# A hybrid decoder trunk on eight cores: all inverse merges ahead of the delta-rule recursion, and the recursion under the attention's projections

## The edit

The inverses of all units are merged ahead of the first unit, many heads in one instruction (16 heads and units at the first level, 8 at the second), in place in `amat`; GpSimd clears the lower blocks instead of building a matrix per unit. The 32x32 blocks are written out contiguously and read back transposed, the factor straight into `amat`. The planner weaves these merges and the recursion of the first seven units between the `aq` and `av` jobs, the eighth (core's own last) and the sample unit between `q`, attention, `z` and `gate` jobs. The recursion leaves the four `dense` banks for the `work` banks; the `dense` banks are handed out in turn in the order of use. The `a` steps are 4.5 us of fill apart instead of 7.0, the fill ahead of the blocks is 8.5 us instead of 5.0, and the decay columns start two jobs earlier in two steps (`cols_x`, `cols_y`). `z` and `gate` tiles are copied out of PSUM raw, and SiLU and sigmoid are applied later to whole tensors (`zfin`, `gfin`). Durations in the planner's table were also changed.

```diff
-A_NS, RC_NS, DIST_NS, TAIL_NS, FILL_LATE, SCORES_LATE = 7000, 3500, 9000, 900, 0, 400
+A_NS, BLOCK_NS, RC_NS, DIST_NS, FILL_LATE, GATES_KEPT = 4500, 8500, 10000, 6000, 250, 3
+MERGES = [("m0z", 0), ("m0z", 1), ("m0r", 0), ("m0r", 1), ("m1z", 0), ("m1z", 1), ("m1r", 0), ("m1r", 1),
+          ("m1z", 2), ("m1z", 3), ("m1r", 2), ("m1r", 3), ("a8i",), ("a8z",), ("a8r",)]
+NBANK = 4
...
+def banks_taken(ev):
+
+    kind = ev[0]
+    if kind == "part":
+        return [(f"emptied_{EMPTIED[ev[1]][0]}", EMPTIED[ev[1]][1])] if ev[2] == 0 else []
+    if kind in ("scores", "pt"):
+        return [({"scores": "s_read", "pt": "pt_made"}[kind], 4 * ev[1] + ev[2] + 1)]
+    if kind in ("scores_s", "pt_s"):
+        return [({"scores_s": "ss_read", "pt_s": "pts_made"}[kind], ev[1] + 1)]
+    if kind == "l2q":
+        return [("l2q_root", ev[1] + 1)]
+    if kind == "qk":
+        return [("egr_made", ev[1] - LASTU + 1), ("qkd_made", ev[1] - LASTU + 1)]
+    if kind == "qkt":
+        return [("qk_turned", ev[1] - LASTU + 1)]
+    return []
...
-    k2, k3, k4 = (job_no("kv", j) for j in (2, 3, 4))
-    for at_job, evs in ((k2 + 1, (("cols_turn",), ("cols_x",))), (k3, (("cols",),)), (k4, (("grow",),))):
+    k2, k3 = (job_no("kv", j) for j in (2, 3))
+    for at_job, evs in ((k2 - 1, (("cols_turn",), ("cols_x",))), (k2, (("cols_y",),)), (k2 + 2, (("cols",),)), (k3 + 1, (("grow",),))):
         run_to(at_job)
         order += evs
-    run_to(job_no("kv", NH, True) + 2)
-
-    ak = job_no("ak", 0)
+    run_to(job_no("kv", NH) + 2)
+
     for u in range(NU):
         order.append(("a", u))
-        fill(A_NS, job_no("ak", 2))
+        fill(A_NS, job_no("ak", 4))
     order.append(("scales",))
-    fill(5000, job_no("ak", 4))
+    fill(BLOCK_NS, job_no("ak", 5))
     for i in range(SUB + 9):
         order.append(("block", i))
         fill(500 + 4.4 * i * i if i < SUB else 2700, job_no("aq", 2))
-    window = job_no("q", 0)
-    run_to(window)
-    stop = job_no("br_a", 0)
-
-
-
-    recursion = [(x, u) for u in range(NU) for x in ("kv", "ks", "vn", "kd")]
-    inverses = []
-    for u in range(NU):
-        inverses += [("rinit", u)] + [(x, u, l) for l in range(levels(u)) for x in ("z", "rz")]
-        inverses += [("qk", u), ("qkt", u)] if u >= LASTU else []
-    norms = [("l2sq",)] + [("l2q", p) for p in range(2)]
-    plan = Plan()
-    while recursion or inverses:
-        queries_left = todo[at[0]][0] <= job_no("q", NH - 1)
-        if norms and recursion and recursion[0][0] == "kv" and not queries_left:
-            recursion[0:0] = norms
-            norms = []
-        heads_of = [(x[0], late, x) for x, late in ((recursion, 0), (inverses, 0)) if x]
-        if queries_left:
+    run_to(job_no("aq", 0))
...
+    plan = Plan()
+    chain = MERGES + [(x, u) for u in range(LASTU) for x in ("kv", "ks", "vn", "kd")] + [(x, LASTU) for x in ("kv", "ks", "vn")]
+    window, stop = job_no("q", 0), job_no("br_a", 0)
+    while todo[at[0]][0] < window:
+        take_from(plan, [chain], window)
+    while todo[at[0]][0] <= job_no("q", NH - 1):
+        take_from(plan, [chain, attention], stop)
+    queries = [("l2sq",), ("l2q", 0), ("l2q", 1), ("qk", LASTU), ("qkt", LASTU)]
+    chain += [("o", LASTU), ("kd", LASTU)] + [(x, SMPU) for x in ("qk", "kv", "ks", "vn", "qkt", "o", "kd")]
+    while chain or attention or queries:
+        take_from(plan, [chain, queries, attention], stop if not attention else job_no("gate", 2 * KD - GATES_KEPT))
+    run_to(job_no("gate", 0))
+    order += [("zfin",), ("osq",)]
+    run_to(job_no("gate", KD))
+    order.append(("gfin", 0))
+    fill(2000, stop)
     order.append(("ofin",))
     run_to(stop)
+    order.append(("gfin", 1))
...
-            steps_at = {AQV: (0,), AQV + 1: (1,), AQV + 8: (2, 3), AQV + 11: (4,)}
+            steps_at = {AQV + 1: (0,), AQV + 2: (1,), AQV + 6: (2, 3), AQV + 7: (4, 5)}
...
-                    sp.dma_start(to[b].rearrange("i n j -> n i j"), of[NUH * b:NUH * b + NUH].rearrange("n (i j) -> n i j", j=BLK)).then_inc(sem("rv_out"), 16)
-            elif step == 4:
-                sp.wait_ge(sem("rv_out"), 16 * 2 * NB)
-                sp.dma_start(tc[:].rearrange("p n j -> p (n j)"), rows_t.rearrange("b i n j -> (b i) (n j)")).then_inc(sem("tc_in"), 16)
+                    sp.dma_start(tc[BLK * b:BLK * b + BLK], blocks_t[NUH * b:NUH * b + NUH].rearrange("n (i j) -> i n j", j=BLK)).then_inc(sem("tc_in"), 16)
             else:
-
-                sp.dma_start(rc[:].rearrange("p n j -> p (n j)"), rows_r.rearrange("b i n j -> (b i) (n j)")).then_inc(sem("rc_in"), 16)
+                for b in range(NB):
+                    part = slice(BLK * b, BLK * b + BLK)
+                    sp.dma_start(amat[part, :, :, part].rearrange("p u h x -> p (u h) x"),
+                                 blocks_r[NUH * b:NUH * b + NUH].rearrange("n (i j) -> i n j", j=BLK)).then_inc(sem("rc_in"), 16)
...
+        def tensor_merge(pe, st, g):
+
+            low, high = slice(0, HALF), slice(HALF, P)
+            units = [(u, h) for u in range(4 * g, 4 * g + 4) for h in range(NH)] if st in ("m0z", "m0r") else [(u, h) for u in (2 * g, 2 * g + 1) for h in range(NH)]
+            first, second = work[2 * (g % 2)], work[2 * (g % 2) + 1]
+            if st == "m0z":
+                if g == 0:
+                    pe.wait_ge(sem("a_made"), NU)
+                    pe.wait_ge(sem("rc_in"), 16 * NB)
+                for c, (u, h) in enumerate(units):
+                    for b in (0, 2):
+                        one, two = slice(BLK * b, BLK * b + BLK), slice(BLK * b + BLK, BLK * b + 2 * BLK)
+                        ins = PE.matmul(work[g][one, BLK * c:BLK * c + BLK], amat[two, u, h, one], amat[two, u, h, two], start=True, stop=True)
+                ins.then_inc(sem("low_z"), 1)
+            elif st == "m0r":
+                pe.wait_ge(sem("tc_in"), 16 * NB)
+                pe.wait_ge(sem("low_z_made"), g + 1)
+                for c, (u, h) in enumerate(units):
+                    for b in (0, 2):
+                        one = slice(BLK * b, BLK * b + BLK)
+                        ins = PE.matmul(work[2 + g][one, BLK * c:BLK * c + BLK], tc[one, NH * u + h], low_z[g][one, c], start=True, stop=True)
+                ins.then_inc(sem("low_r"), 1)
+            elif st == "m1z":
+                pe.wait_ge(sem("low_r_made"), g // 2 + 1)
+                pe.wait_ge(sem("low_zeroed"), g // 2 + 1)
+                if g < 2:
+
+                    pe.wait_ge(sem("low_z_made" if g == 0 else "low_r_made"), 2)
+                else:
+                    pe.wait_ge(sem("r_merged"), g - 1)
+                    pe.wait_ge(sem("high_z_made"), g - 1)
+                for c, (u, h) in enumerate(units):
+                    PE.transpose(first[low, HALF * c:HALF * c + HALF], amat[low, u, h, low], ident[low, low])
+                for c, (u, h) in enumerate(units):
+                    ins = PE.matmul(second[low, HALF * c:HALF * c + HALF], amat[high, u, h, low], amat[high, u, h, high], start=True, stop=True)
+                ins.then_inc(sem("high_z"), 1)
+            elif st == "m1r":
+                pe.wait_ge(sem("t_made"), g + 1)
+                pe.wait_ge(sem("high_z_made"), g + 1)
+                t, z = ((tsb0, zsb0), (tsb1, zsb1))[g % 2]
+                for c in range(2 * NH):
+                    ins = PE.matmul(first[low, HALF * c:HALF * c + HALF], t[:, c], z[:, c], start=True, stop=True)
+                ins.then_inc(sem("high_r"), 1)
...
+            elif st == "o":
+                pe.wait_ge(sem("vn_made"), u + 1)
+                pe.wait_ge(sem("qk_turned"), u - LASTU + 1)
+                pe.wait_ge(sem("qg_made"), u - LASTU + 1)
+                for h in range(NH):
+                    PE.matmul(work[1][:, P * h:P * h + n], S_u[:, h], qg[:, h, 0:n], start=True, stop=False)
+                    ins = PE.matmul(work[1][:, P * h:P * h + n], vn[0:n, h], qkt[0:n, h, 0:n], start=False, stop=True)
+                ins.then_inc(sem("o_done"), 1)
...
-                ins = A.activation(zT[:, i], bank[:, 0:OWN], ACT.Silu)
+                ins = A.activation(zT[:, i], bank[:, 0:OWN], ACT.Copy)
             elif kind == "gate":
-                ins = A.activation(gT[:, i], bank[:, 0:OWN], ACT.Sigmoid)
+                ins = A.activation(gT[:, i], bank[:, 0:OWN], ACT.Copy)
...
+                elif ev[0] == "zfin":
+                    act.wait_ge(sem("emptied_s"), EMPTIED[job_no("z", NH - 1)][1])
+                    A.activation(zT[:], zT[:], ACT.Silu).then_inc(sem("z_made"), 1)
+                elif ev[0] == "gfin":
+                    some = slice(KD * ev[1], KD * ev[1] + KD)
+                    act.wait_ge(sem("emptied_s"), EMPTIED[job_no("gate", some.stop - 1)][1])
+                    A.activation(gT[:, some], gT[:, some], ACT.Sigmoid).then_inc(sem("gates_made"), 1)
...
+        def vector_merge(dve, st, g):
+
+            some, low = slice(4 * g, 4 * g + 4), slice(0, HALF)
+            if st == "m0z":
```

(75 more changed lines are left out.)

424 lines of the change are left out of this document (185 added, 239 removed).

## The program it belongs to

```python
G = cumsum(log_a);  decay = exp(G_i - G_j) for i >= j
a_mat = strictly_lower(kb @ k^T * decay)            # kb = k * beta
w, u  = (I + a_mat)^-1 @ [kb * exp(G), v * beta]
for each chunk:                                     # the recursion
    v_new = u_c - w_c @ S
    o_c   = qg_c @ S + qk_c @ v_new
    S     = S * g_last + kd_c^T @ v_new
o_a = rms_norm(o) * silu(z)
o_b = dilated sliding-window attention (3 groups of heads)
x  += (sigmoid(gate_a) * (o_a @ w_br_a) + sigmoid(gate_b) * (o_b @ w_br_b)) @ w_out
x  += relu(h2 @ w_up)^2 @ w_down
```

## The kernel as it stood

| what | us |
| --- | --- |
| median of 3 runs | 605.62 (603.8 to 610.94) |
| span of the profiled execution, slowest core | 602.0 (cores 591.2 to 602.0) |
| TensorE (PE) busy | 551.9, 92% |
| VectorE (DVE) busy | 271.5, 45% |
| ScalarE (ACT) busy | 200.5, 33% |
| GpSimd (POOL) busy | 68.3, 11% |
| share of PE in the chain that ended last | 73% |
| mean granted clock, die 0 and die 1 | 0.955, 0.955 |

### Profiler output for the unedited kernel

The page is one execution under the profiler, slowest core; times in us unless marked ns, Lnnn a source line. Parts: engine busy times, 40 slices in busy tenths (PEclk is TensorE's granted clock), DMA queues, the critical chain, the costliest instruction groups (busy, mean ns, idle before and its releaser), DMA issues.

```text
span 602.0 us, 10327 instructions; the slowest of 8 cores (591.2 to 602.0 us)
## 1 busy us (share of the span) xinstructions
PE 551.9 (92%) x4345; PEld 509.2 (85%) x4345; DVE 271.5 (45%) x573; ACT 200.5 (33%) x442; POOL 68.3 (11%) x41
## 2 busy tenths in 40 slices
PE   1899599999988999868989999999999999999995
PEld 0779599999988989856678877799998999999995
DVE  2997536788739960146656745210304211100002
ACT  5824632655341122335433454253310311100001
POOL 0104113433433010110000100000000000000000
PEclk9999799999998999996769999779799999999999
DMA  8952106111074046497000000036299988888860
GB/s 209 273 115 71 5 33 210 35 36 37 1 172 140 39 60 186 142 204 219 0 2 2 2 1 19 19 105 209 75 295 318 363 293 290 294 283 284 278 239 36
DMA packets 41048, 84.19 MB, mean 140 GB/s; under 512 B 17740, under 2 KB 22396, under 8 KB 40828
## 3 DMA queue, kind: packets, MB, share of 16 engines
q1 hardware_dynamic: 38632, 80.85, 45.3%
q10 hardware_dynamic: 2372, 2.70, 1.7%
HBM read 80.01 MB, written 4.83 MB: 141 GB/s over the span
## 4 chain that ended last, share of the span: by engine, by line
PE 73%; DVE 11%; DMA 8%; ACT 4%; issue 2%; SPq 1%; POOL 1%; DVEq 0%; ACTq 0%
PE dense L836 28%; PE dense L829 16%; PE dense L819 9%; DMA wR<-in_wbig 3%; PE work L1050 3%; PE dense L965 2%; DVE cv L1583 2%; PE dense L1034 2%; DMA wR_late<-in_wbig 2%; DMA out_conv<-qraw 2%; PE dense L960 2%; PE dense L954 1%; PE dense L1041 1%; DVE wL L772 1%; PE work L855 1%
## 5 line engine op out<-in xcount | busy, mean ns | idle before, releaser
L829 PE MATMUL dense<-hH,wH 128*128 128x342 f32 (+3 forms) x288 | 94.6, 329 | 3.1 <-DVE kT L1479 2.5
L829 PE MATMUL dense<-hL,wH 128*128 128x342 f32 (+3 forms) x288 | 93.0, 323 | 0.0
L829 PE MATMUL dense<-hH,wL 128*128 128x342 f32 (+3 forms) x288 | 92.8, 322 | 0.0
L836 PE MATMUL dense<-hown,wR 128*128 128x132 f32 (+1 forms) x480 | 65.5, 296 | 0.9 <-DVE kT L1479 0.4
L836 PEld LDWEIGHTS dense<-hown,wR 128*128 128x128 f32 x480 | 61.9, 205 | 2.8 <-issue 1.1
L829 PEld LDWEIGHTS dense<-hH,wH 128*128 128x128 f32 x288 | 55.9, 194 | 4.9 <-DVE kT L1479 2.7
L829 PEld LDWEIGHTS dense<-hL,wH 128*128 128x128 f32 x288 | 55.8, 194 | 0.2
L829 PEld LDWEIGHTS dense<-hH,wL 128*128 128x128 f32 x288 | 55.9, 194 | 0.0
L768 POOL TENSOR_TENSOR wL<-wR,wH 128x1024 fp32r<-128x1024 f32 x16 | 38.5, 2407 | 139.5 <-ACT wH L764 139.5
L1583 DVE SCALAR_TENSOR_TENSOR cv<-raw,cw_sb,cv 128x1031 f32<-128x1031 f32 x24 | 41.9, 1746 | 14.2 <-ACT cv L1149 13.6
L819 PE MATMUL dense<-wH,hH 128*128 128x256 f32 (+1 forms) x144 | 40.6, 282 | 3.7 <-DVE wL L772 2.4
(11 more groups left out here) (277 smaller groups left out, 944.3 us busy)
## 6 DMA issues: line engine op xcount, KB each, us to landing
wR<-in_wbig SPq DMA_DIRECT2D x86, 512.0 KB, 5.2
wR_late<-in_wbig SPq DMA_DIRECT2D x36, 512.0 KB, 5.4
rows<-in_x SPq DMA_DIRECT2D x4, 684.0 KB, 15.4
growb<-grow_d ACTq DMA_DIRECT2D x1, 1536.0 KB, 11.5
wR_late<-in_wbr SPq DMA_DIRECT2D x4, 384.0 KB, 7.5
wR<-in_wbr SPq DMA_DIRECT2D x4, 384.0 KB, 9.3
rows<-in_x SPq DMA_DIRECT2D x2, 688.0 KB, 8.6
out_win<-in_cw SPq DMA_DIRECT2D x2, 512.0 KB
```

Source lines behind the costliest of these rows:

```text
L829: ins = PE.matmul(bank[0:m, 0:hi - lo], x, y[:, k, lo:hi], start=(k == 0 and t == 0), stop=(k == KD - 1 and t == len(terms) - 1))
L836: ins = PE.matmul(bank[:, 0:n], raw_tile(w)[:, k], x, start=(p == 0), stop=(p == len(parts) - 1))
```

## A guess before measuring

TensorE, busy for 92% of the span, was taken to bound the kernel, leaving its idle time and lowered clock to win. The sum was 605.6 - 7 (columns) - 16 (merges, recursion) + 3.5 (`a` steps) = 586 us, range 572 to 603.

## Timing with the edit

New time over old: 1.037, so slower.

The change made the kernel slower: 631.61 us (median of 4 runs, 628.69 to 633.59) against 607.02 us before in the same rounds, a ratio of 1.037 (95% interval 1.032 to 1.043). The prediction was 586 us.

A forecast was written before the change was run, and what follows sets the result against it.

The forecast's parts named there:

- The decay columns would wait 5 us less and win 7 us in all: Decay columns, started two jobs earlier: 5 us of TensorE's 6.5 us wait and 2 us of clock won.
- Merges and recursion under the value tiles would recover 16 us: Start of recursion, 270 to 315 us: 14 of 17 us won under value tiles' dense matmuls, plus 2 us of gaps before.
- Tighter `a` steps would cost 3.5 us: `a` stage, fill 7.0 to 4.5 us: near 60 us of VectorE work in about 55 us, TensorE waits some 3.5.
- Raw z and gates are worth nothing: `z` and gate tiles copied raw: saves ScalarE table loads, off the path, so nothing won.
- The strongest way to the other side: `a` and block stages: VectorE delays evictions and taps, blocks late, recursion's gaps unfilled; 614 us; chance of slower 0.09.

The follow-up runs named there:

- all three orders put right: Changed kernel with value tile's load ahead of block transfers, first block transfers at their former places, decay columns in one step: 616.9 us, ratio 1.018.

## Review

### Why the prediction was wrong

It forecast 586 us with a range of 572 to 603; the kernel took 631.61, slower by 3.7%.

"Lost" below is TensorE's idle time plus its busy time times the missing part of its clock, the median over the eight cores. The stage of the queries runs from the first query projection to the first branch projection; the merges and the recursion stand in it.

The main cause of the loss: TensorE comes to the merges of all inverses before what it needs there has arrived. In the changed kernel it idles 9 to 13 us on every core just ahead of them, for a value tile whose load SyncE issues only behind the transfers of the inverted blocks, and comes out of the wait at half clock (1.2 GHz). On the slowest core the half clock lasts 47.8 us, the first 9 of them within the wait; on the others 10 to 17 us. With the tile's load alone put forward the kernel took 623 to 627 us, because it then waited for the blocks themselves (4.5 us on the slowest core). With the planner also told that the blocks arrive 10 us later, so that the merges started 6.3 us later, behind more dense matmuls, it took 597.4 us, 2% faster than the kernel before, although the rest of the change was left as it was. So 26 to 29 of the 34 us between the changed kernel and that one hang on the place of the merges, with the recursion that moves with it.

How much of it is clock: with the tile's load ahead, the first block transfers back at their old place and the columns in one step, the merges took some 32 us at half clock on seven cores. With the wait for the blocks filled with useless matmuls besides, the clock stayed full, and the merges took 19.1 us; that run started its merges 14.2 us later and ended only 2.8 us later, so some 11 us are the clock there.

Not all of it is the wait. When the merges moved, the recursion moved with them: three units were done under the value tiles instead of six, and more of it stood among attention. By the traces 13.9 us of the loss went up to the last merge (idle 12.2 to 2.7, clock 4.4 to 0), and 10.3 us behind it (idle 14.3 to 8.5, clock 18.8 to 14.3). An estimate by the times says much the same: with the wait for the tile filled by 22.2 us of useless matmuls the changed kernel took 633.9 us; 611.7 without these 22.2 us, 20 less than the changed kernel and 14 more than 597.4. By this reckoning the larger part hangs on the wait and its clock, and some two fifths on the recursion's place, which no run changed by itself.

The Trainium skill, "TensorE: Matmul & The Clock Gate", section "HAM oscillation — how this bites in real kernels", tells of the same pattern: a wait for data between groups of matmuls throttles TensorE again, and the next group starts cold. By that rule the trace agrees as far as the start goes: a granted clock of 0.85 in the stretch of the wait and of 0.50 in the one behind it. How long it lasts is read from this case alone: up to 38.7 us after TensorE was busy again.

Point by point:

- *The decay columns would wait 5 us less and win 7 us in all.* Wrong. The wait grew from 6.5 to 9.4 us. I took the two steps as one that only starts earlier. In VectorE's order the split let a convolution in between, which waits for ScalarE's own part; the second step started at 68.85 us although its input was there at 60. With both steps together at the new place the wait was 1.0 us and the stage 7.6 us shorter.
- *Merges and recursion under the value tiles would recover 16 us.* This is the step that failed. I asked whether there is enough dense work to fill the gaps and not when the blocks and the tile land, and put nothing in the sum for a wait in front of the merges or for the clock behind it. The stage of the queries lost 37.0 us before the change and 49.2 after, where I had expected about 21. Under the value tiles themselves the recursion's gaps were filled, as forecast: behind the merges TensorE lost only 3.1 us of idle time and 1.7 of clock there. But from the last value-tile matmul to the first branch projection it still lost 11.2 + 16.8 us, against 13.2 + 19.0 before the change; with the tile's load ahead and the merges later these were 5.4 + 10.7. That the merges ahead of the recursion are sound is shown by the kernel with the tile's load ahead and the merges later: 27.2 us lost in the stage, 10 less than before the change, though not 16.
- *Tighter `a` steps would cost 3.5 us.* Right in kind, mis-sized: 11.1 us more were lost in the stage, 7.2 idle and 3.9 clock. VectorE's queue was the cause for part of it, as forecast (2.6 us on the `a` matrices, 4.5 us on an eviction). But the blocks came back no earlier for it: the last `a` product was done 8 us sooner than before and the first block transfer was still issued 4.3 us later (171.99 us against 167.67, slowest cores), since it was put behind one more tile load; VectorE then idled 11.3 us for the blocks. With the columns in one step it was issued at 164.3 us, and with its old place too at 149.9 (medians over the cores).
- *Raw z and gates are worth nothing.* Nothing in the traces speaks against it; it was not tried by itself.
- *The strongest way to the other side: VectorE holds evictions back, the blocks arrive late, the recursion finds no dense work; 614 us.* The blocks did arrive late for their use, but by SyncE's order and the time at which the planner takes them as landed, not by VectorE, and the recursion did run under the value tiles. I didn't price what the clock adds behind a wait.

SyncE of the changed kernel (core 2), where the first block transfer stands behind two tile loads that last up to 171.95 us:

```profile
157.05 14.90 SPq L679 DMA_DIRECT2D wR<-in_wbig  x2
171.99 3.69 SPq L687 DMA_DIRECT2D blocks_a<-amat  x4
```

and of the kernel before (core 0):

```profile
167.67 2.29 SPq L678 DMA_DIRECT2D blocks_a<-amat  x4
```

### What to carry to other kernels

When a step is moved earlier, look up when each of its inputs lands, and what stands ahead of that input in the queue that issues it: here a tile's load, the block transfers and a vector step each stood behind something unrelated, and the work that was to fill the gaps couldn't help. A wait of TensorE in front of a row of small matmuls can cost more than the wait; put dense work ahead of them and let them start late rather than early: with the merges, and the recursion behind them, planned 10 us later the kernel was over 25 us faster. Splitting a step in an in-order queue also lets other steps in between, so read what stands there.

### What the runs showed of the hardware that I had not expected

- The granted clock stayed at one half for up to 47.8 us. For the last 38.7 of them TensorE was busy, with the merges (32x32 and 64x64 matmuls) and the dense matmuls between and behind them, and the clock came back 3.7 us after the last merge matmul. The same merges took 19.0 us (full clock throughout), 19.5 to 21.8 us (part of them at half clock) or some 32 us (half clock for nearly all of it). What decides between a short and a long stretch is not shown. It was long, 34 us or more, on one core of eight in the changed kernel, two with the tile's load alone moved, three with the columns alone in one step, seven with all three orders put right and three with the `a` steps 7.0 us apart again as well. It is not the length of the wait: in this order that was 9 to 13, 2 to 6, 5 to 14, 2 to 8 and 13 to 19 us. On core 2 and core 3 of the changed kernel the same 60 us read

```profile
225.00:285.00 60.00, 48.79 (x579) 45.17 (x578) 12.72 (x21) 7.11 (x16) 6.98 (x10) 0.60 0.31 74
```

```profile
225.00:285.00 60.00, 47.24 (x691) 44.35 (x690) 16.10 (x33) 13.40 (x36) 6.98 (x10) 0.89 0.32 77
```

  and they differ by 112 matmuls and, in the end, by 16 us (626.8 and 610.6). The kernel's time is that of the slowest core, so one such core sets it; but the next slowest, core 0 with a half clock of 17.1 us, took 621.8, so here the long stretch made the kernel 5 us slower and not 16.
- Transfers in many pieces of 128 bytes (a block's row of 32 values) were slow to issue: the eight that bring the blocks back held SyncE for 3.17 + 4.64 = 7.8 us, 1 us each in the mean (0.3 to 2.0), where the contiguous transfer that sends all blocks out took 0.33. In the kernel with all three orders put right the blocks landed 22 us after they had been sent out (214.7 to 236.8 us, core 3).
